# Two output tiles of a weight slab computed in step, block by block, in a decoder layer's last two projections

**Profiler page.** The page is one execution under the profiler, slowest core; times in us unless marked ns, Lnnn a source line. Parts: engine busy times, 40 slices in busy tenths (PEclk is TensorE's granted clock), DMA queues, the critical chain, the costliest instruction groups (busy, mean ns, idle before and its releaser), DMA issues.

```text
span 2144.2 us, 29993 instructions
## 1 busy us (share of the span) xinstructions
PE 2121.2 (99%) x10076; PEld 1772.7 (83%) x10076; DVE 1498.6 (70%) x2955; ACT 1015.3 (47%) x1900; POOL 165.5 (8%) x244
## 2 busy tenths in 40 slices
PE   9999999999999999999999999999999999999996
PEld 8888888888888888888888888888888888888885
DVE  7577777776666677677767655566677777786788
ACT  7355555553443354544444443344455455443453
POOL 1001101110000000000101010000011100010110
PEclk9999999999999999999999999999999999999997
DMA  9525556654553454354535565344487685888876
GB/s 333 185 94 171 163 167 176 177 173 152 141 162 123 138 159 142 109 157 132 167 112 171 174 191 175 101 128 134 142 296 271 217 271 188 278 250 286 241 209 230
DMA packets 128634, 390.64 MB, mean 182 GB/s; under 512 B 14944, under 2 KB 17376, under 8 KB 127200
## 3 DMA queue, kind: packets, MB, share of 16 engines
q1 hardware_dynamic: 107104, 283.56, 38.3%
q0 software_dynamic: 21440, 105.92, 20.5%
HBM read 339.88 MB, written 139.72 MB: 224 GB/s over the span
## 4 chain that ended last, share of the span: by engine, by line
PE 94%; DVE 4%; issue 1%; ACT 0%; DMA 0%; DVEq 0%; SPq 0%
PE acc L947 24%; PE acc L949 24%; PE acc L948 24%; PE lv L1039 3%; PE ms L949 2%; PE tr L949 2%; PE tr L947 2%; PE ms L948 2%; PE tr L948 2%; PE ms L947 2%; PE so L1048 1%; PE so L1051 1%; PE so L1028 1%; DVE w_lo L1774 1%; DVE act_lo L1793 0%
## 5 line engine op out<-in xcount | busy, mean ns | idle before, releaser
L947 PE MATMUL acc<-act_hi,w_lo 128*128 128x512 f32 x2368 | 951.7, 402 | 0.8 <-DVE feat L2208 0.5
L949 PE MATMUL acc<-act_hi,w_hi 128*128 128x512 f32 x2368 | 923.8, 390 | 0.0
L948 PE MATMUL acc<-act_lo,w_hi 128*128 128x512 f32 x2368 | 922.8, 390 | 0.0
L1254 ACT CAST w_hi<-w_raw 128x1024 fp32r<-128x1024 f32 x339 | 343.7, 1048 | 450.3 <-PE acc L949 337.8
L949 PEld LDWEIGHTS acc<-act_hi,w_hi 128*128 128x128 f32 x2368 | 444.4, 188 | 94.5
L947 PEld LDWEIGHTS acc<-act_hi,w_lo 128*128 128x128 f32 x2368 | 445.6, 188 | 87.5 <-issue 3.0
L948 PEld LDWEIGHTS acc<-act_lo,w_hi 128*128 128x128 f32 x2368 | 445.8, 188 | 84.7 <-issue 1.2
L1774 DVE TENSOR_TENSOR w_lo<-w_raw,w_hi 128x1024 fp32r<-128x1024 f32 x339 | 402.5, 1221 | 112.8 <-ACT w_hi L1254 107.3
L1330 ACT ACTIVATE work<-work 128x512 f32<-128x512 f32 x120 | 75.4, 628 | 125.5 <-DVE work L1830 124.9
L1844 DVE COPY_PREDICATED work<-mask_sb,lv 128x256 f32<-128x256 uint8 x168 | 88.8, 529 | 7.5
L1268 ACT ACTIVATE work<-work 128x512 f32<-128x512 f32 x64 | 40.5, 632 | 94.5 <-DVE work L1810 94.5
(11 more groups left out here) (366 smaller groups left out, 2465.5 us busy)
## 6 DMA issues: line engine op xcount, KB each, us to landing
w_raw<-in_slabs SPq DMA_DIRECT2D x276, 512.0 KB, 4.5
w_sums<-in_slabs POOLq DMA_DIRECT2D x96, 512.0 KB, 5.8
w_raw<-w_sums SPq DMA_DIRECT2D x64, 512.0 KB, 4.9
w_sums<-w_sums POOLq DMA_DIRECT2D x32, 512.0 KB, 3.9
work<-e_scratch SPq DMA_DIRECT2D x56, 256.0 KB, 5.0
t_sums<-y_scratch POOLq DMA_DIRECT2D x24, 512.0 KB, 6.9
feat<-in_x_feat SPq DMA_DIRECT2D x8, 1024.0 KB, 11.9
e_scratch<-work SPq DMA_DIRECT2D x32, 256.0 KB, 5.8
```

Source lines behind the costliest of these rows:

```text
L947: nc.tensor.matmul(ps, lhs_lo, rhs_hi, start=start, stop=False)
L948: nc.tensor.matmul(ps, lhs_hi, rhs_lo, start=False, stop=False)
L949: return nc.tensor.matmul(ps, lhs_hi, rhs_hi, start=False, stop=stop)
L1254: nc.scalar.copy(w_hi[par][:, j, :], w_raw[j][:, :]).then_inc(w_hi_ready, 1)
```

**Timings so far.**

- median of 3 runs: 2146.5 us (2146.35 to 2147.21)
- profiled execution, its own time: 2146.18 us
- span of that profile: 2144.2 us
- TensorE busy: 2121.2 us (99%)
- VectorE busy: 1498.6 us (70%)
- ScalarE busy: 1015.3 us (47%)
- chain that ended last: TensorE 94%, VectorE 4%

**Task.**

```python
u = rms_norm(x, norm_mix_w)
proj = u @ w_in                      # split into two groups of heads
y_h, y_g = ...                       # chunked gated linear attention, norm, SiLU gate
h = x + concatenate([y_h, y_g]) @ w_out
e = rms_norm(p @ ple_proj, ple_norm_w)
gate = sigmoid(rms_norm(h, ple_gate_norm_w) @ ple_gate_w + ple_gate_b)
h = h + gate * e
return rms_norm(h, final_norm_w)
```

**Modification.** In gate slabs 0 to 26 and output slabs 10 to 26 the loop over tile and block is turned: block 0 of tile 0, block 0 of tile 1, block 1 of tile 0, and so on, three matmuls each, into two banks in turn. The waits for a tile's bank and its weights stay ahead of that tile's first block; the waits for activation fills stay ahead of tile 0's blocks; hooks (other small products put between blocks) stay at the same step number. The gate stage's loop, which the output stage's matches:

```diff
-                for j in range(2):
+                pairs = [(j, k) for j in range(2) for k in range(HK)]
+                if n < GATE_SLABS - 1:
+                    pairs = [(j, k) for k in range(HK) for j in range(2)]
+                for step, (j, k) in enumerate(pairs):
                     at = gate_place(n, j)
-                    pe.wait_ge(out_free[at], gate_turn(n) + 1)
-                    pe.wait_ge(w_hi_ready, g * 2 + (j + 1))
-                    pe.wait_ge(w_lo_ready, g * 2 + (j + 3))
-                    for k in range(HK):
-                        if fill is not None and j == 0:
-                            pe.wait_ge(act_hi_ready, fill_no(fill[0], fill[1] + k))
-                            pe.wait_ge(act_lo_ready, fill_no(fill[0], fill[1] + k))
-                        cols = slice(k * P, (k + 1) * P)
-                        last = passes(out_banks[at][:, :], w_hi[par][:, j, cols], w_lo[par][:, j, cols],
-                                      act_hi[:, place + k, :], act_lo[:, place + k, :], k == 0, k == HK - 1)
-                        if k == HK - 1:
-                            last.then_inc(acc_ready, 1)
-                        if j * HK + k in hooks:
-                            hooks[j * HK + k]()
+                    if k == 0:
+                        pe.wait_ge(out_free[at], gate_turn(n) + 1)
+                        pe.wait_ge(w_hi_ready, g * 2 + (j + 1))
+                        pe.wait_ge(w_lo_ready, g * 2 + (j + 3))
+                    if fill is not None and j == 0:
+                        pe.wait_ge(act_hi_ready, fill_no(fill[0], fill[1] + k))
+                        pe.wait_ge(act_lo_ready, fill_no(fill[0], fill[1] + k))
+                    cols = slice(k * P, (k + 1) * P)
+                    last = passes(out_banks[at][:, :], w_hi[par][:, j, cols], w_lo[par][:, j, cols],
+                                  act_hi[:, place + k, :], act_lo[:, place + k, :], k == 0, k == HK - 1)
+                    if k == HK - 1:
+                        last.then_inc(acc_ready, 1)
+                    if step in hooks:
+                        hooks[step]()
```

More of the change, by code:

```diff
@@ L977, in out_parts @@
                 fill = {0: (2, 0), 4: (2, HK), 8: (10, 0), 12: (11, 0), 16: (12, 0), 20: (13, 0), 24: (14, 0)}.get(n)
-                for j in range(2):
+                pairs = [(j, k) for j in range(2) for k in range(HK)]
+                if WIDE + 2 <= n < OUT_SLABS - 1:
+                    pairs = [(j, k) for k in range(HK) for j in range(2)]
+                for step, (j, k) in enumerate(pairs):
                     bank = out_banks[out_place(n, j)]
-                    pe.wait_ge(out_free[out_place(n, j)], out_turn(n) + 1)
-                    if n == WIDE + 1:
-                        pe.wait_ge(y_ready, HALVES * HEADS + 1)
-                    pe.wait_ge(w_hi_ready, g * 2 + (j + 1))
-                    pe.wait_ge(w_lo_ready, g * 2 + (j + 3))
-                    for k in range(HK):
-                        if fill is not None and j == 0:
-                            pe.wait_ge(act_hi_ready, fill_no(fill[0], fill[1] + k))
-                            pe.wait_ge(act_lo_ready, fill_no(fill[0], fill[1] + k))
-                        cols = slice(k * P, (k + 1) * P)
-                        last = passes(bank[:, :], w_hi[par][:, j, cols], w_lo[par][:, j, cols],
-                                      act_hi[:, place + k, :], act_lo[:, place + k, :],
-                                      k == 0, k == HK - 1)
-                        if k == HK - 1:
-                            last.then_inc(acc_ready, 1)
-                        elif n == OUT_SLABS - 1 and j == 1 and k % 2 == 1:
-                            last.then_inc(act_free, 1)
-                        if j * HK + k in hooks:
-                            hooks[j * HK + k]()
@@ new lines, in out_parts @@
+                    if k == 0:
+                        pe.wait_ge(out_free[out_place(n, j)], out_turn(n) + 1)
+                        if n == WIDE + 1:
+                            pe.wait_ge(y_ready, HALVES * HEADS + 1)
+                        pe.wait_ge(w_hi_ready, g * 2 + (j + 1))
[3 more added lines that the diff above has]
+                        pe.wait_ge(act_lo_ready, fill_no(fill[0], fill[1] + k))
@@ new lines, in out_parts @@
+                    cols = slice(k * P, (k + 1) * P)
+                    last = passes(bank[:, :], w_hi[par][:, j, cols], w_lo[par][:, j, cols],
+                                  act_hi[:, place + k, :], act_lo[:, place + k, :],
+                                  k == 0, k == HK - 1)
+                    if k == HK - 1:
+                        last.then_inc(acc_ready, 1)
+                    elif n == OUT_SLABS - 1 and j == 1 and k % 2 == 1:
+                        last.then_inc(act_free, 1)
```

**Estimate beforehand.** TensorE was taken to bound both stages; a tail 2.2 to 2.8 us later plus some 0.5 us for ScalarE waits and copies gave 2146.5 + 3 = 2149.5 us, range 2146.0 to 2155.5.

**After the run.** New time over old: 1.0056, so slower.

| | before | after |
|---|---|---|
| median of 5 runs each | 2146.5 us (2144.7 to 2147.21) | 2157.58 us (2153.43 to 2163.07) |
| profiled execution | 2146.18 us | 2153.43 us |
| its span | 2144.2 us | 2151.6 us |
| TensorE busy | 2121.2 us | 2122.9 us |

The ratio is 1.0056, 95% interval 1.0041 to 1.0071: slower by 0.56%, which is 11.1 us of the medians. The profiled execution is the fastest of the five, 7.4 us of span over the one before.

What follows compares the result with a forecast made beforehand.

Steps and rivals of the forecast that it cites:

- What bounds the kernel: Both stages: TensorE bounds them, a slab of 48 products takes 10.9 us, and alternating banks should be free.
- The late end of the first tile puts VectorE 2.8 us behind: At gate slab 20, VectorE begins the second tile 2.8 us late, and its later rows keep that shift.
- Stalls at gate slabs 24 and 25: Shifted low weights come after their need at these two slabs: 1.4 us of stall, then 0.8 us more.
- 2.2 us of stalls in all: TensorE's predicted stalls: 1.4 us at gate slab 24 and 0.8 us at gate slab 25.
- A flat 0.5 us for waits on ScalarE: Allowance of some 0.5 us for waits on ScalarE and copies that now fall after both tiles.
- the earlier busy phase: Earlier busy phase: low weights shifted by the same 2.8 us end just before their need, with no stall.
- the tail: End of the kernel: it follows both engines and comes 2.2 to 2.8 us later.
- A stall costs its length: Gate slabs 24 and 25: stalls of 1.4 and 0.8 us enter the forecast at their length, with nothing further.
- The strongest other way: Output stage and phases with DMA waits on VectorE also lose slack; several slabs stall 1 to 2 us each: 2156 us.

Runs made afterwards that it cites:

- the late end alone: Kernel before, with tile 0's last block put after tile 1's seventh in the slabs the change turns: 2155.2 us, ratio 1.004.
- the early need of the weights alone: Kernel before, with tile 1's first block right after tile 0's first, then tile 0 finished, then tile 1: 2148.49 us, ratio 1.0004.
- the change's second trace: Trace from running the unaltered change again, against the kernel before: median 2157.4 us, ratio 1.005; profiled execution 2157.22 us.

**Why the prediction was wrong.**

It said 2149.5 us, at most 2155.5, with the better chance (0.58) on a change within 0.2%; it was 2157.6, 0.56% slower. A slab here is two output tiles (0 and 1) of 24 products each; in step, the blocks of the two alternate. VectorE makes the low half of each slab's weights and works off its tiles.

**What bounds the kernel: right.** TensorE waited for nothing between 1580 and 2119 us before, and a slab of 48 products took 10.88 us. In step a slab without a wait takes 10.88 us too, so going from bank to bank after every three products is free, and nothing was to be won.

**The late end of the first tile puts VectorE 2.8 us behind: right.** It took up the second tile of gate slab 20 at 0.20 us after that slab's end before, and at 2.99 us after it in step.

**Stalls at gate slabs 24 and 25, where low weights come too late, 1.4 + 0.8 us: right in kind, a little small.** They were 1.7 (0.6 in slab 23, which ends when 24 can start, and 1.1 in slab 24) and 0.8 us. Half of the difference is the 0.15 us between the end of the low weights and the product that needs them, which the sum left out.

**2.2 us of stalls in all, at those two slabs alone: this step failed.** The sum put every other place at nothing, having looked at the low weights of gate slabs 4 to 8 and 24 and 25 only. In the first trace of the change the stalls were 7.6 us in all, mainly since two further places had too little slack (the time by which an input is ready ahead of its need):

- Gate slab 1: 2.7 us (slab 0 1.0 longer, slab 1 1.7). In the kernel before, the low weights of its first tile ended 0.19 us ahead of its start and those of the second 2.1 us after it, which the old order forgave since it wanted them at half slab. VectorE and ScalarE make the last eight fills of the gate's activations around them. Needed 0.7 us into the slab, they stall it: with the early need kept and the late end undone, gate slab 1 alone was longer, by 1.6 us, and the kernel took 2148.5 us against 2147.2. The other 1.0 us, at the slab's start, comes from the output stage, where the prediction had seen no cost: the tiles of output slab 26 end together, ScalarE squares one of them before it makes high weights, and the low weights behind are 1.1 us late from there on. A flat 0.5 us for waits on ScalarE was all that the sum had for such a wait. With gate slabs 0, 1 and 19 to 25 back in the old order it was the one stall of size left (2148.8 us).
- The row sum in gate slab 21: 2.1 us. Two small products in mid-slab wait for a running sum of VectorE that ended 6.6 us into the slab before and 9.4 us into it now, and the products are due after 7.5 us. They aren't a tile's product and weren't in the sum. With them moved five blocks later the kernel took 2154.0 us against 2146.7: 7.3 us over, and no longer 10.2.

**In the earlier busy phase, from gate slab 4 on, the shifted low weights still end just before their need, and the tail comes as late as TensorE's stalls, or up to 0.6 us later: nearly right.** Gate slab 9 lost 0.2 us, and the tail grew by 0.6 us beyond TensorE's own delay.

**A stall costs its length, as the sum takes for granted: too small in some executions.** One stall of 2.0 us put into the kernel before, by an earlier row sum, made its median 2.6 us longer. But in one of the two traces of the change the waits at gate slab 1 were followed by a stretch of 3.5 us with 10 products and a granted clock of 0.52, and slab 1 took 1.55 us more. With it, that execution's losses are 9.3 us in the slabs and 0.6 in the tail, against 10.2 us between the medians of its session.

**The strongest other way it named, 2156 us, came closer, and in part by its mechanism.** It had stalls of 1 to 2 us at several slabs, from slack lost in the output stage and where VectorE waits for loads. The output stage itself lost nothing, but made 1.0 us of the stall at gate slab 1; the other dear places wait for no load.

**The main cause.** The first tile of a slab ends 0.7 us before the second instead of 5.4 us, so VectorE, which used the half slab between them, falls 2.8 us behind, and TensorE waits for its products at places that had less slack than that. The second tile's weights, needed 0.7 us into the slab and not 5.4, add a smaller part. Shown by taking the halves of the change apart: the late end alone gave 2155.2 us, 8.0 over before, the early need of the weights alone 2148.5, 1.3 over (its interval holds no change at all), and the whole 2157.4, 10.2 over. And by place: with the nine gate slabs 0, 1 and 19 to 25 in the old order and 35 slabs in step, 2148.8 us. Of the six waits in the trace, five name VectorE's low weights or its running sum as what ended them, and the sixth follows the end of low weights by 0.21 us.

**What isn't settled is the scatter.** The change's runs lie from 2153.4 to 2163.1 us. Its two traces, 3.7 us apart, differ by 2.0 us in the stages ahead of the change, 1.55 of half clock and 0.2 at gate slab 18, whose low weights had only 0.8 us left. With the row sum moved, slab 18 lost 0.7 us where loads of weights came later. What the runs above 2157.2 us had more, no trace shows.

**What to carry to other kernels.**

The order in which a full engine makes its products sets when the others get theirs: tiles that end together hand the next engine all its work at once, and tiles that start together want all their inputs at once. Before such a turn, go through every wait of the full engine in the stretch, small inserted products and the first slabs after a change of stage too, and write down how early its input is today; a shift that one place forgives stalls another, and the stalls add up: four places made 7.4 us here. Busy shares don't tell: VectorE was busy 70% of the time.

**What the runs showed of the hardware.**

TensorE's granted clock went from 1.0 to 0.5 (from 2.4 to 1.2 GHz) for a few microseconds right behind short waits of otherwise unbroken work. It stands in three of the seven traces of changed kernels: behind the wait of 1.85 us in slab 21 of the kernel with the late end alone, with products 0.43 us apart and not 0.23, 1.6 us lost; and behind two waits of about 0.8 and 1.4 us, 2.3 us apart, at gate slab 1 in the change's second trace and in that of the change with a later row sum, 1.55 and 1.4 us lost. The same two waits left the clock at 1.0 in the first trace of the change. So did the wait of 1.84 us in slab 21 in both its traces, and that of 1.78 us put into the kernel before. The kernel before, which doesn't wait there, shows none until its tail.

The Trainium skill, page "TensorE: Matmul & The Clock Gate", section "HAM oscillation — how this bites in real kernels", describes a kernel in which TensorE waits some 3 to 5 us for DMA between groups of matmuls: the clock gate throttles it in the wait, and the next group starts at half rate. These traces agree in the half rate behind a wait, with a granted clock of 0.50 and products 0.43 us apart. Their waits were shorter than those, and did it in one execution and not in the next.
